# A hybrid scan and mixture-of-experts kernel: a scan unit's setup moved into the unit before it

## The chip, the cores and the metric

The kernel runs on one core of a Trainium2 chip. The metric is the time of one execution on the device in microseconds, with the median of three runs for the kernel before. Lower is better. The engines are named as in the profile: PE is TensorE (PEld its weight loads), DVE is VectorE, ACT is ScalarE, POOL is GpSimd, SP is SyncE.

## What is computed

Two layers of a diffusion backbone over 256 context and 256 latent tokens of width 1024. Each layer has a mixer and a mixture of 64 experts. The change touches only the mixer's scans, three groups of heads that run in both directions over the tokens, and here above all the gated DeltaNet (a triangular solve per chunk) and HGRN2 (decayed scores).

```python
def _gdn_scan(q, k, v, g, beta, s0):
    gam = jnp.cumsum(to_chunks(g), axis=-1)
    decay = _masked_exp(gam[..., :, None] - gam[..., None, :], incl)
    kb = kc * bc[..., None]
    a_strict = jnp.where(strict, jnp.einsum('bchtk,bchsk->bchts', kb, kc) * decay, 0.0)
    lhs = a_strict + jnp.eye(CHUNK, dtype=a_strict.dtype)
    rhs = jnp.concatenate([vc * bc[..., None], kb * jnp.exp(gam)[..., None]], axis=-1)
    sol = lax.linalg.triangular_solve(lhs, rhs, left_side=True, lower=True, unit_diagonal=True)
    ...
def _hgrn2_scan(q, logf, k, v, s0):
    ...
        w = _masked_exp(b[:, :, None] - b[:, None, :], causal)
        att = jnp.einsum('bthk,bshk,btshk->bhts', qc, kc, w)
```

Context tokens read only context; each latent scan starts from the final context state of its direction. In the last layer the context's outputs are not wanted, only its states.

## The kernel before

The mixer of a layer runs as 8 **units** (`UNITS`): four chunks of 128 tokens, each in two directions, alternating. A unit's four DeltaNet heads, four HGRN heads and eight Mamba (SSD) heads are worked on together. In layer 0 all units are wanted. In layer 1 units 0 to 3 are context: they make states but no outputs, and this document calls them **short**; units 4 to 7 are wanted.

Each engine has its own program, in an order written out by hand, and the engines wait for each other by counting semaphores. The steps that matter, with the names in the code:

- TensorE makes a unit's **key decays** (`decays(u, Mg, ...)`) and **key products** (`key_products`). ScalarE exponentiates the decays into `Eg` (`e_gdn`); VectorE multiplies both and beta into the triangular matrix `AT` (`keys`) and the query matrix (`queries`).
- ScalarE copies the diagonal **quarters** of `AT` (`own_quarters`, L1080). GpSimd cuts 8x8 blocks out of them (`own_blocks`), TensorE **replicates** these (`repeats`), and VectorE inverts the blocks by forward **substitution** (`own_inverse`: a copy of `unit8`, seven rounds of a product and a subtraction, one last product with `blk`).
- From these blocks the inverse `W` is doubled in three rounds (`MID`) and one last one. In a round TensorE makes two product sets, ScalarE copies the first to SBUF (`half_copy`) and VectorE subtracts the second from `W` (`w_next`). GpSimd makes the level masks that a round reads (`masked`). The first round starts with **turns** (transposes) of the blocks.
- HGRN's scores come in seven levels: GpSimd makes level differences (`hgrn_levels`, L745) and multiplies them (`levels_mul`), ScalarE exponentiates them (`states`), TensorE multiplies (`h_products`, four sets of **score products**), VectorE copies each set under a mask (`h_levels`, L1513, the **masked copies**), and the next set waits for that.
- For SSD, ScalarE builds decay steps, TensorE sums them (**wide decays**, `decays(u, Ms, ...)`), ScalarE exponentiates (`E`), VectorE masks the scores (`scores`) a unit later, and TensorE and VectorE make outputs and state (`ssd_outputs`, `ssd_new_state`, `ssd_out`, `ssd_state`). `xdt` and `xw` are the SSD inputs that GpSimd weights.
- State updates on VectorE: `hgrn_state`, `gdn_end`, `ssd_state`. The **readouts** of the DeltaNet state wait for `hgrn_state` (PSUM banks).

VectorE's helpers record nearly all its operations at a few lines (L1238, L1241, L1247), so that its instructions are told apart by shape. Matmuls stand at L1881 and transposes at L1885; in fp32 one matmul leaves two records.

## Time and profile before

| | |
|---|---|
| median of 3 runs | 2752.66 us (2750.4 to 2753.8) |
| profiled execution | 2754.93 us |
| its span | 2753.1 us |
| PE / DVE / ACT / POOL busy in the span | 87% / 42% / 24% / 22% |
| mean granted TensorE clock | 0.929 |
| scans of layer 0 | about 310 to 640 us |
| scans of layer 1 | about 1748 to 2040 us |

A busy share is an average over the whole program, most of which are matmuls over expert weights that the change leaves alone. The granted clock is a share of 2.4 GHz: 1.00 is that level, 0.50 is 1.2 GHz, and what lies between is a stretch in which it changed. In a timeline row, the bracket gives the engine's idle time before the instruction and what ended it.

### The profile page before, as it was taken

The numbers are of one execution on the slowest core, as the hardware profiler recorded it, in microseconds if no ns is written. First come the engines' busy times: TensorE is split into PE (matmuls) and PEld (weight loads), VectorE is DVE, ScalarE is ACT, GpSimd is POOL, SyncE is SP. The second block draws the span as 40 slices with busy tenths as digits, with TensorE's granted clock in tenths as the row PEclk, the third lists the DMA queues.
The fourth block names the chain that finished last, engine by engine and source line by source line (L and its number), as shares of the span: only waits on it lengthen the run. The fifth ranks groups of instructions, "written<-read, shape, count | busy, mean of one in ns | idle before, by whom it ended". The sixth has DMA issues, their size and how long they took to land.

```text
span 2753.1 us, 44355 instructions
## 1 busy us (share of the span) xinstructions
PE 2387.2 (87%) x14316; PEld 1576.4 (57%) x14317; DVE 1169.9 (42%) x2831; ACT 660.1 (24%) x1223; POOL 617.2 (22%) x740
## 2 busy tenths in 40 slices
PE   5999788888889999899996898777878899999996
PEld 2446677777645555555554345566776555555553
DVE  4442366666423333333333352455653333333333
ACT  2116343432301111111111215423321111111111
POOL 0000354550002222222221000124420122222221
PEclk9999888889989999999998899877889999999998
DMA  6652300002539999999996342100026899999995
GB/s 255 239 183 68 44 1 1 1 1 79 234 105 364 360 357 350 327 346 339 363 334 191 135 170 75 37 1 1 1 67 254 305 366 371 386 355 366 374 366 171
DMA packets 187950, 574.19 MB, mean 209 GB/s; under 512 B 55774, under 2 KB 99110, under 8 KB 148902
## 3 DMA queue, kind: packets, MB, share of 16 engines
q1 hardware_dynamic: 162982, 520.48, 50.9%
q0 software_dynamic: 24832, 51.97, 8.1%
q8 instruction: 76, 1.25, 0.2%
q14 instruction: 60, 0.49, 0.1%
HBM read 554.89 MB, written 53.15 MB: 221 GB/s over the span
## 4 chain that ended last, share of the span: by engine, by line
PE 63%; DMA 13%; DVE 10%; issue 5%; POOLq 2%; ACT 2%; DVEq 2%; SPq 1%; ACTq 1%; POOL 0%
PE ps L1881 58%; DMA featT<-ffn_rows,idx_in 8%; PE ps L1885 5%; DVE R L1238 3%; DMA R<-ffn_rows,idx_in 3%; DVE R L1513 1%; POOLq L828 1%; DMA R<-in_exp_up 1%; ACT R L916 1%; DVE R L1241 1%; POOLq L669 1%; DVEq L1235 1%; ACT L916 1%; ACTq L913 1%; DVEq L1567 1%
## 5 line engine op out<-in xcount | busy, mean ns | idle before, releaser
L1881 PE MATMUL ps<-R 128*64 128x256 f32 (+7 forms) x8848 | 1397.2, 386 | 56.1 <-DVEq L1567 19.1
L1881 PEld LDWEIGHTS ps<-R 128*64 128x64 f32 (+3 forms) x8848 | 856.3, 164 | 465.2 <-issue 250.8
L916 ACT ACTIVATE R<-ps 128x256 f32<-128x256 f32 (+3 forms) x339 | 153.4, 453 | 990.6 <-PE ps L1881 898.4
L1881 PE MATMUL ps<-featT,ring 128*128 128x512 f32 (+1 forms) x768 | 315.1, 567 | 0.3 <-issue 0.3
L1238 DVE TENSOR_TENSOR R<-R,ps 128x256 f32<-128x256 f32 (+2 forms) x208 | 122.2, 588 | 426.6 <-ACT R L916 366.3
L1881 PEld LDWEIGHTS ps<-featT,ring 128*128 128x128 f32 x768 | 148.2, 197 | 163.4 <-issue 158.6
L1241 DVE TENSOR_SCALAR R<-ps,idx_out 128x512 f32<-128x512 f32 x128 | 96.1, 751 | 274.3 <-PE ps L1881 274.3
L1247 DVE COPY R<-ps 128x512 f32<-128x512 f32 (+2 forms) x280 | 153.7, 549 | 129.6 <-PE ps L1885 101.8
L852 POOL DMA_INDIRECT ffn_sum_odd<-R,idx_out x64 | 103.9, 1623 | 442.3 <-issue 294.5
L852 POOL DMA_INDIRECT ffn_sum_even<-R,idx_out x64 | 94.7, 1480 | 472.4 <-DVE idx_in L1238 354.7
L916 ACT ACTIVATE R<-ps,idx_out 128x512 f32<-128x512 f32 x128 | 88.0, 687 | 384.6 <-PE ps L1881 384.6
L1885 PE MATMUL ps<-ident,featT 128*128 128x128 f32 x864 | 117.8, 280 | 43.9 <-DMA featT<-ffn_rows,idx_in 33.0
L1881 PE MATMUL ps<-ring,R 128*128 128x128 f32 (+3 forms) x688 | 147.3, 350 | 8.4 <-ACT R L916 3.3
L1885 PE MATMUL ps<-ident,R 128*128 128x128 f32 x648 | 113.4, 294 | 45.4 <-DVE R L1238 28.1
L1885 PEld LDWEIGHTS ps<-ident,featT 128*128 128x128 f32 x864 | 93.7, 141 | 85.4 <-DMA featT<-ffn_rows,idx_in 49.8
L821 POOL DMA_INDIRECT featT<-ffn_rows,idx_in x96 | 94.8, 988 | 201.6 <-issue 201.6
L1881 PEld LDWEIGHTS ps<-ring,R 128*128 128x128 f32 (+1 forms) x688 | 115.1, 208 | 29.5 <-issue 19.5
L745 POOL TENSOR_TENSOR R<-R 128x256 f32<-128x256 f32 x84 | 49.5, 620 | 353.0 <-DVEq L1471 350.3
L1176 ACT ACTIVATE R<-ps 128x512 f32<-128x512 f32 x128 | 76.4, 597 | 194.9 <-PE ps L1885 194.9
L1881 PE MATMUL ps<-ring,featT 128*128 128x256 f32 x512 | 115.0, 385 | 1.0 <-issue 1.0
L1885 PEld LDWEIGHTS ps<-ident,R 128*128 128x128 f32 x648 | 72.6, 147 | 66.3 <-DVE R L1238 29.8
L1881 PEld LDWEIGHTS ps<-ring,featT 128*128 128x128 f32 x512 | 98.6, 194 | 17.4 <-issue 4.0
(215 smaller groups left out, 1973.3 us busy)
## 6 DMA issues: line engine op xcount, KB each, us to landing
R<-in_exp_gate SPq DMA_DIRECT2D x128, 1024.0 KB, 9.8
R<-in_exp_up SPq DMA_DIRECT2D x128, 1024.0 KB, 19.4
R<-in_exp_down SPq DMA_DIRECT2D x128, 1024.0 KB, 18.5
R<-in_w_mod SPq DMA_DIRECT2D x48, 1024.0 KB, 7.8
ring<-in_w_in SPq DMA_DIRECT2D x30, 1024.0 KB, 5.3
ring<-in_w_out SPq DMA_DIRECT2D x4, 1024.0 KB, 6.8
R<-in_w_out SPq DMA_DIRECT2D x4, 1024.0 KB, 6.5
ffn_sum_odd<-zero SPq DMA_DIRECT2D x6, 512.0 KB, 8.9
```

The costliest lines, as they stand in the source:

```text
L669: pool.drain()
L745: ins = G.tensor_tensor(e7[:, j, :].rearrange("p (n w) -> p n w", w=w), v, v[:, :, mid:mid + 1].to_broadcast([P, 2 * P // w, w]), ALU.subt ...
L821: pool.indirect_dma_start(xg[s][0:n, :], None, f_dram, bass.IndirectOffsetOnAxis(idxG[s][0:n, 0:1].bitcast(U32), 0), bounds_check=TOK - 1, ...
L828: wide = pool.value_load(more[0:1, at_], min_val=0, max_val=1)
L852: pool.indirect_dma_start((acc_dram, acc_odd)[s % 2], bass.IndirectOffsetOnAxis(idxS[s][0:n, 0:1].bitcast(U32), 0), oe[s % 2][0:n, :], Non ...
L916: do(C.activation(out_, in_, func, **kw), name)
L1176: do(C.activation(xgT[b][:, 0:4, :].rearrange("p k t -> p (k t)"), ps[:, 0, :], ACT.Identity), "xt_sb")
L1238: do(V.tensor_tensor(out_, a, b, op), name)
L1241: do(V.tensor_scalar(out_, a, s1, s2, op0, *(() if op1 is None else (op1,))), name)
L1247: do(V.tensor_copy(out_, in_), name)
L1881: return MM(out_, lhsT, rhs, start=start, stop=stop)
L1885: return nc.tensor.transpose(out_, in_, ident[0:k, 0:k])
```

## The change

Most of a unit's setup moves into the unit before it, one step ahead. TensorE makes the next unit's key decays right after the readouts (before: in the second round) and its key products in the first round (before: in the third). ScalarE prepares the decay steps two units ahead and copies the quarters in the second round (before: after the last copy of the inverse). GpSimd cuts the blocks and makes the first mask before its SSD inputs. TensorE replicates in the third round (before: at the unit's end), and VectorE runs the substitution for the next unit behind the third subtraction and the SSD outputs. In return the SSD work of the predecessor comes later: score masking, outputs and state, one round each. `Eg` gets a third buffer, since it now lives longer. No arithmetic is added. The diff, cut:

```diff
--- before.py
+++ after.py
@@ -245,7 +245,7 @@
-        Eg = X[:, 0, :].rearrange("p (b h t) -> p b h t", b=2, h=HH)
+        Eg = [*(X[:, 0, q * HH * P:(q + 1) * HH * P].rearrange("p (h t) -> p h t", h=HH) for q in range(2)), cut(HH, P)]
@@ -778,27 +778,28 @@
                         wait("at_ready", 2 * u + 2, l)
-                        do(G.tensor_tensor(Eg[:, u % 2, :, :], Eg[:, u % 2, :, :], tri[:, d, :].unsqueeze(1).to_broadcast([P, HH, P]), ALU.mult))
+                        do(G.tensor_tensor(Eg[u % 3][:, :, :], Eg[u % 3][:, :, :], tri[:, d, :].unsqueeze(1).to_broadcast([P, HH, P]), ALU.mult))
+                    if u + 1 < U:
+                        own_blocks(u + 1)
+                        if wanted:
+                            wait("h_ps", (un - 1) * 4 + 1, l)
+                        hgrn_levels(u + 1, (0, 1))
+                        masked(u + 1, 0)
                     if wanted:
...
                         do(G.tensor_tensor(by_head(xdt[:, :]), xs(c), heads(dt_[:, c, d, 0:HS]), ALU.mult))
+                    if u + 1 < U:
+                        if wanted:
+                            wait("h_ps", (un - 1) * 4 + 2, l)
+                        hgrn_levels(u + 1, (2, 3))
                     if i < NT - 1:
...
                     if u + 1 < U:
-                        wait("at_ready", 2 * u + 3, l)
-                        if wanted:
-                            wait("h_ps", (un - 1) * 4 + 1, l)
-                        hgrn_levels(u + 1, (0, 1))
-                        own_blocks(u + 1)
-                        masked(u + 1, 0)
                         masked(u + 1, 1)
-                        if wanted:
-                            wait("h_ps", (un - 1) * 4 + 2, l)
-                        hgrn_levels(u + 1, (2, 3))
                         if wanted:
@@ -1095,6 +1096,7 @@
                 e_gdn(0)
+                do(steps(Mg, 1, range(HS, NDEC)), "m_ready")
                 own_quarters(0)
@@ -1108,16 +1110,18 @@
                     f(eb[:, :], bh[:, :], ACT.Exp, "eb_ready")
+                    if u + 1 < U:
+                        e_gdn(u + 1)
                     for a in range(MID):
...
                         if a == 0:
-                            if u + 1 < U:
-                                steps(Mg, u + 1, range(HS, NDEC))
+                            if u + 2 < U:
+                                steps(Mg, u + 2, range(HS, NDEC))
                             act.drain().then_inc(S["m_ready"], 1)
...
                             if u + 1 < U:
-                                e_gdn(u + 1)
+                                own_quarters(u + 1)
                             if wanted:
@@ -1125,9 +1129,7 @@
                     wait("p_ps", (u + 1) * NP, l)
-                    f(Pm[hi, :, 0:HD], ps[hi, 1, 0:HH * HD].rearrange("p (h t) -> p h t", h=HH), ACT.Identity, "p_sb")
-                    if u + 1 < U:
-                        own_quarters(u + 1)
+                    f(Pm[hi, :, 0:HD], ps[hi, 2, 0:HH * HD].rearrange("p (h t) -> p h t", h=HH), ACT.Identity, "p_sb")
                     wait("q_ps", (u + 1) * NQ, l)
@@ -1607,15 +1609,13 @@
                 queries(0)
+                own_inverse(0)
                 for u, (i, d, c) in enumerate(UNITS):
...
                         hgrn_out(u - 1)
-                    own_inverse(u)
-                    if u:
                         hgrn_state(u - 1)
-                        scores(u - 1)
                     gdn_rhs(u)
@@ -1627,20 +1627,24 @@
                         gdn_end(u - 1)
-                        ssd_out(u - 1)
-                    w_next(u, 1)
-                    if wanted:
-                        h_levels(u, 0)
-                    if u:
-                        ssd_state(u - 1)
                     if more_:
...
                         keys(u + 1)
+                        queries(u + 1)
+                    w_next(u, 1)
+                    if u:
+                        scores(u - 1)
+                    if wanted:
+                        h_levels(u, 0)
                     w_next(u, 2)
+                    if u:
+                        ssd_out(u - 1)
+                    if more_:
+                        own_inverse(u + 1)
                     if wanted:
                         h_levels(u, 1)
-                    if more_:
-                        queries(u + 1)
+                    if u:
+                        ssd_state(u - 1)
                     if wanted:
@@ -2126,7 +2130,7 @@
-                        ins = mm(ps[:, 5, HW + q * HD:HW + (q + 1) * HD], Eg[:, u % 2, q, :], vn[:, q * HD:(q + 1) * HD])
+                        ins = mm(ps[:, 5, HW + q * HD:HW + (q + 1) * HD], Eg[u % 3][:, q, :], vn[:, q * HD:(q + 1) * HD])
@@ -2150,7 +2154,6 @@
                         h_state(u - 1)
-                        ssd_scores(u - 1)
@@ -2168,6 +2171,15 @@
                     ins.then_inc(S["gks_ps"], 1)
+
+                    if more_:
+                        wait("at_ready", 2 * u + 2, l)
+                        if outs(l, u - 1) if u else 0:
+                            wait("e_ssd", outs(l, u - 1), l)
+                        if u > 1:
+                            wait("ssd_sb", 2 * u - 2, l)
+                        wait("m_ready", 2 * u + 1 if u else 2, l)
+                        decays(u + 1, Mg, HH, 6).then_inc(S["pre_ps"], 1)
@@ -2183,19 +2195,6 @@
                             ends(u - 1)
-                        if a == 1 and more_:
-
-                            wait("at_ready", 2 * u + 2, l)
-                            if u:
-                                wait("ssd_sb", 2 * u - 1, l)
-                            wait("m_ready", 2 + 2 * u, l)
-                            decays(u + 1, Mg, HH, 6).then_inc(S["pre_ps"], 1)
-                        if a == 2 and more_:
-                            wait("e_gdn", u + 2, l)
-                            if u:
-                                wait("ssd_sb", 2 * u, l)
-                            key_products(u + 1, 0)
-                            key_products(u + 1, 1).then_inc(S["pre_ps"], 1)
@@ -2205,37 +2204,46 @@
-                        if a == 0 and u:
-                            ssd_outputs(u - 1)
+                        if a == 0 and more_:
+                            wait("e_gdn", u + 2, l)
+                            key_products(u + 1, 0)
+                            key_products(u + 1, 1).then_inc(S["pre_ps"], 1)
                         if a == 1:
+                            if u:
+                                wait("at_ready", min(2 * u + 4, 2 * U), l)
+                                ssd_scores(u - 1)
                             if wanted:
...
                                 h_products(u, 0)
+                        if a == 2:
                             if u:
-                                ssd_new_state(u - 1)
-                        if a == 2 and wanted:
-                            wait("h_cp", (un - 1) * 4 + 1, l)
-                            h_products(u, 1)
+                                ssd_outputs(u - 1)
+                            if more_:
+                                repeats(u + 1)
+                            if wanted:
+                                wait("h_cp", (un - 1) * 4 + 1, l)
+                                h_products(u, 1)
...
                     for q in range(HH):
-                        ins = mm(ps[hi, 1, q * HD:(q + 1) * HD], AT[u % 2][lo, q, hi], Wu[lo, 0, q, lo])
+                        ins = mm(ps[hi, 2, q * HD:(q + 1) * HD], AT[u % 2][lo, q, hi], Wu[lo, 0, q, lo])
                     ins.then_inc(S["p_ps"], 1)
-                    if wanted:
-                        wait("h_cp", (un - 1) * 4 + 2, l)
-                        h_products(u, 2)
+                    if u:
+                        ssd_new_state(u - 1)
                     wait("p_sb", (u + 1) * (NP + 1) - 1, l)
...
                     if wanted:
+                        wait("h_cp", (un - 1) * 4 + 2, l)
+                        h_products(u, 2)
                         wait("h_cp", (un - 1) * 4 + 3, l)
                         h_products(u, 3)
-                        wait("m_ready", 3 + 2 * u, l)
-                        wait("at_ready", 2 * u + 4, l) if more_ else wait("ssd_sb", 2 * u, l)
+                        wait("m_ready", 4 + 2 * u, l)
+                        wait("ssd_sb", 2 * u, l)
                         decays(u, Ms, HS, 6).then_inc(S["ssd_pre"], 1)
@@ -2246,8 +2254,6 @@
                         ins.then_inc(S["ke_ps"], 1)
-                    if more_:
-                        repeats(u + 1)
                     h_out(u)
```

VectorE, from the third subtraction of a wanted unit to the next unit's first state update. In the rows, `R<-ps,R 128x4x7` is the first product of the substitution, `R<-R,blk` its last, `R<-lev,ps` a masked copy. Before:

```order
L1238 TENSOR_TENSOR ring<-ring,ps 128x2x256 [waits q_ps] x2
L1513 COPY_PREDICATED R<-lev,ps 128x64x4 [waits h_ps]
L1513 COPY_PREDICATED R<-lev,ps 128x32x8
L1464 SCALAR_TENSOR_TENSOR X<-ps,R,X 128x128 x4
L1513 COPY_PREDICATED R<-lev,ps 128x16x16 [waits h_ps]
...
L1238 TENSOR_TENSOR featT<-featT,ps 128x256 [waits ho_ps]
L1247 COPY R<-unit 128x32
L1238 TENSOR_TENSOR R<-ps,R 128x4x7 [waits pre_ps]
...
L1238 TENSOR_TENSOR R<-R,blk 128x512 [waits vn_ps]
L1535 SCALAR_TENSOR_TENSOR R<-R,hdec,ps 64x64 [waits hs_ps]
```

And with the change:

```order
L1240 TENSOR_TENSOR ring<-ring,ps 128x2x256 [waits q_ps] x2
L1240 TENSOR_TENSOR R<-ps,R 128x512 [waits ssd_ps]
...
L1249 COPY R<-unit 128x32
L1240 TENSOR_TENSOR R<-ps,R 128x4x7 [waits pre_ps]
...
L1240 TENSOR_TENSOR R<-R,blk 128x512 [waits vn_ps]
L1515 COPY_PREDICATED R<-lev,ps 128x64x4 [waits h_ps]
L1515 COPY_PREDICATED R<-lev,ps 128x32x8
L1568 SCALAR_TENSOR_TENSOR R<-R,ps 128x64 [waits st_ps]
...
L1515 COPY_PREDICATED R<-lev,ps 128x16x16 [waits h_ps]
```

The SSD outputs and the whole substitution moved from elsewhere to between the third subtraction and the second masked copies; the queries (`X<-ps,R,X`) left this place for an earlier one.

GpSimd, from the query mask of a wanted unit to its end. `R<-R,blkq` starts the blocks, `R<-R,lev` is a level mask, L745 a level difference, and `R<-R 128x512` is `xdt` or `xw`. Before:

```order
L781 TENSOR_TENSOR X<-X,tri 128x512 [waits at_ready]
L785 TENSOR_TENSOR R<-R 128x512
L789 TENSOR_TENSOR R<-R 128x512
L745 TENSOR_TENSOR R<-R 128x256 [waits at_ready,h_ps]
L745 TENSOR_TENSOR R<-R 128x256
L720 TENSOR_TENSOR R<-R,blkq 128x128 [waits dq_sb]
...
L714 TENSOR_TENSOR R<-R,lev 128x512 [waits at_ready,p_ps]
L714 TENSOR_TENSOR R<-R,lev 128x512 [waits p_ps]
L745 TENSOR_TENSOR R<-R 128x256 [waits h_ps]
L745 TENSOR_TENSOR R<-R 128x256
L745 TENSOR_TENSOR R<-R 128x256 [waits h_ps]
```

And with the change:

```order
L720 TENSOR_TENSOR R<-R,blkq 128x128 [waits dq_sb]
...
L714 TENSOR_TENSOR R<-ring,lev 128x512 [waits at_ready,p_ps]
L791 TENSOR_TENSOR R<-R 128x512 [waits ssd_ps]
L745 TENSOR_TENSOR R<-R 128x256 [waits h_ps]
L745 TENSOR_TENSOR R<-R 128x256
L799 TENSOR_TENSOR R<-R 128x512 [waits st_ps]
L714 TENSOR_TENSOR R<-ring,lev 128x512 [waits p_ps]
L745 TENSOR_TENSOR R<-R 128x256 [waits h_ps]
```

The blocks and the first mask come earlier; two differences, the state's weighted input and the second mask now stand behind TensorE's SSD outputs, score products and new state.

## Rows read from the trace of the kernel before

**Rows 1.** Timeline, ScalarE, L1080 alone: start us, us, engine, line, operation

```profile
350.01 1.26 ACT L1080 ACTIVATE R<-R 32x128 f32<-32x128 f32 x4
...
598.33 1.26 ACT L1080 ACTIVATE R<-R 32x128 f32<-32x128 f32 x4
...
1780.28 1.26 ACT L1080 ACTIVATE R<-R 32x128 f32<-32x128 f32 x4
...
1872.95 1.26 ACT L1080 ACTIVATE R<-ring 32x128 f32<-32x128 f32 x4
```

**Rows 2.** Windows: us, busy (records) of PE PEld DVE ACT POOL, PEclk, DMA, GB/s

```profile
350.01:598.33 248.32, 203.89 (x1632) 190.45 (x1632) 160.08 (x439) 92.97 (x204) 126.19 (x203) 0.86 0.00 1
1780.28:1872.95 92.67, 65.24 (x417) 58.08 (x418) 48.60 (x153) 25.57 (x69) 24.30 (x32) 0.78 0.00 1
1872.95:1994.32 121.37, 95.61 (x724) 88.17 (x724) 74.14 (x203) 45.47 (x102) 62.69 (x101) 0.82 0.00 1
```

**Rows 3.** Timeline, TensorE, layer 0, turn from unit 2 to 3

```profile
433.70 1.24 PE L1881 MATMUL ps<-R 64*128 64x64 f32 x16 [0.77 <-DVEq L1518]
434.87 3.57 PE L1881 MATMUL ps<-tri,ring 128*128 128x128 f32 x16
...
445.53 1.11 PE L1885 MATMUL ps<-ident,R 128*128 128x128 f32 x4 [3.33 <-DVE R L1238]
```

**Rows 4.** Timeline, VectorE: unit 2's first subtraction, the substitution, unit 3's first subtraction

```profile
412.63 0.69 DVE L1238 TENSOR_TENSOR ring<-ring,ps 128x512 f32<-128x512 f32 x1 [1.24 <-PE ps L1881]
...
440.90 0.26 DVE L1247 COPY R<-unit 128x32 f32<-128x32 f32 x1
...
444.79 0.69 DVE L1238 TENSOR_TENSOR R<-R,blk 128x512 f32<-128x512 f32 x1
...
453.47 0.69 DVE L1238 TENSOR_TENSOR R<-R,ps 128x512 f32<-128x512 f32 x1 [1.27 <-PE ps L1881]
```

**Rows 5.** Timeline, GpSimd and ScalarE at the same turn

```profile
438.17 2.95 POOL L745 TENSOR_TENSOR R<-R 128x256 f32<-128x256 f32 x5 [0.26 <-issue]
...
438.69 1.49 ACT L916 ACTIVATE R<-ps 128x256 f32<-128x256 f32 x2 [5.35 <-PE ps L1885]
...
441.77 3.94 ACT L916 ACTIVATE R<-R 128x1792 f32<-128x1792 f32 x3 [1.60 <-POOLq L752]
...
445.80 1.31 ACT L916 ACTIVATE R<-ps 128x256 f32<-128x256 f32 x3
```

**Rows 6.** Windows of TensorE at the same turn: us, busy (records), granted clock, DMA

```profile
445.00:447.00 2.00, 1.29 (x5) 0.50 0.00 0
451.00:453.00 2.00, 2.00 (x16) 0.82 0.00 0
```

**Rows 7.** VectorE inside unit 2 (window: us, busy), and the score masking (timeline)

```profile
412.50:433.56 21.06, 16.24 (x39) 1.00 0.00 1
...
446.93 0.43 DVE L1238 TENSOR_TENSOR ps<-ps,tri 128x256 f32<-128x256 f32 x1 [0.19 <-issue]
...
447.43 1.22 DVE L1238 TENSOR_TENSOR R<-R,ps 128x1024 f32<-128x1024 f32 x1
```

**Rows 8.** Timeline: GpSimd's weighted input; GpSimd beside the substitution of a short unit

```profile
463.71 1.04 POOL L789 TENSOR_TENSOR R<-R 128x512 f32<-128x512 f32 x1 [5.57 <-PE ps L1881]
...
1816.28 1.26 POOL L714 TENSOR_TENSOR R<-ring,lev 128x512 f32<-128x512 f32 x1 [0.25 <-issue]
...
1816.50 1.07 DVE L1238 TENSOR_TENSOR R<-R 128x24 f32<-128x24 f32 x1
...
1818.77 0.17 DVE L1238 TENSOR_TENSOR R<-R 128x16 f32<-128x16 f32 x1
```

**Rows 9.** Timeline of a short unit: last subtractions, turns, SSD state update

```profile
1808.05 1.47 DVE L1238 TENSOR_TENSOR R<-R,ps 128x512 f32<-128x512 f32 x2
...
1821.22 1.12 PE L1885 MATMUL ps<-ident,ring 128*128 128x128 f32 x4 [2.98 <-DVE ring L1238]
...
1834.63 1.62 DVE L1566 SCALAR_TENSOR_TENSOR R<-R,ps 128x64 f32<-128x64 f32 x8 [0.18 <-PE ps L1881]
```

More of the change, by code:

```diff
@@ L371, in build @@
             ("tok_ps", NT), ("tok_d", NT), ("tok_a", NT), ("s_init", 1),
-            ("m_ready", 1 + 2 * U), ("pre_ps", 3 * U), ("e_gdn", U), ("at_ready", 2 * U), ("nt_ready", U * (MID + 1)),
+            ("m_ready", 2 + 2 * U), ("pre_ps", 3 * U), ("e_gdn", U), ("at_ready", 2 * U), ("nt_ready", U * (MID + 1)),
             ("dq_sb", U), ("p_ps", U * NP), ("p_sb", U * (NP + 1)), ("q_ps", U * NQ), ("t_ready", NQ * U),
@@ L1070, in e_gdn @@
                     wait("pre_ps", 3 * u + 1, l)
-                    f(Eg[:, u % 2, :, :].rearrange("p h t -> p (h t)"), ps[:, 6, :], ACT.Exp, "e_gdn")
+                    f(Eg[u % 3][:, :, :].rearrange("p h t -> p (h t)"), ps[:, 6, :], ACT.Exp, "e_gdn")
                 def own_quarters(u):
@@ L1464, in keyed @@
                         V.scalar_tensor_tensor(out_[:, q, :], ps[:, 7 - q % 2, at_ + (q // 2) * P:at_ + (q // 2 + 1) * P],
-                                               beta[:, c, d, q:q + 1], Eg[:, u % 2, q, :], ALU.mult, ALU.mult)
+                                               beta[:, c, d, q:q + 1], Eg[u % 3][:, q, :], ALU.mult, ALU.mult)
                 def keys(u):
@@ L1474, in queries @@
                     if UNITS[u][2] in live:
-                        keyed(u, Eg[:, u % 2, :, :], HW)
+                        keyed(u, Eg[u % 3][:, :, :], HW)
                     dve.drain().then_inc(S["at_ready"], 1)
@@ L2104, in ssd_new_state @@
                         wait("ssd_sb", 2 * u + 1, l)
-                        wait("at_ready", 2 * u + 4, l)
+                        wait("at_ready", min(2 * u + 6, 2 * U), l)
                         wait("kw_ready", u + 1, l)
```

## The prediction

> **What bounds the kernel now.** I first looked for the stretch that the diff touches. It is the two scans; their pace shows in ScalarE's copies of the quarters, which run once per unit [rows 1]. From 350.01 to 598.33 us there are six periods of layer 0, so 41.4 us each. From 1780.28 to 1872.95 us there are three periods of layer 1 whose chunk is context and not wanted ("short" units), 30.9 us each. The windows between those marks [rows 2] say what limits them: no DMA to speak of, TensorE busy for 203.9 of 248.3 us at a mean granted clock of 0.86, and for 65.2 of 92.7 us at 0.78; VectorE busy for 160 of 248 us. No engine is full, so the period is a ring of waits, and part of TensorE's busy time is work at the lower clock level.
>
> Then the timeline of one wanted unit, the turn from unit 2 to unit 3 of layer 0. TensorE's last score products of unit 2 end where the eight wide decays begin, at 434.87 us; after the rest of its work it stands idle for 3.33 us until the substitution's last VectorE write, and starts the turns at 445.53 us [rows 3]. VectorE's substitution is a chain of 16 dependent instructions from 440.90 to 445.48 us, so 4.58 us for little data [rows 4]. Beside it, GpSimd makes its level differences from 438.17 us and ScalarE exponentiates them from 441.77 to 445.71 us [rows 5]. **Two chains end together there**: the substitution at 445.48 and ScalarE at 445.71 us. Taking away the first alone would give little; what matters is that the second is also freed, which the change does by giving GpSimd the quarters and masks earlier.
>
> The idle time also costs clock: after it the granted clock is 0.50, the 1.2 GHz level, and it is back at 2.4 GHz only in the window from 451 us on [rows 6].
>
> Measured from the wide decays, the first subtraction of the next unit's inverse comes at 453.47 us, so the **seam** takes 18.6 us; from the same subtraction of unit 2 (412.63) to those decays, the **inside** takes 22.2 us [rows 3, 4]. Together 40.8 us, a usual period.
>
> **The seam after the change.** From the end of the score products: GpSimd has only the last three of its five differences left (2.95 us for five, so 1.8 us) and one more of that size, 2.4 us in all. ScalarE first has its end copy and the wide exponential (1.49 us) behind the wide decays. Those are 16 records; they took 3.57 us at 1.2 GHz, so 1.8 us at 2.4 GHz, or 0.11 us a record [rows 3, 5]. So ScalarE is free at 3.7 us, exponentiates until 7.7 us (3.94), and has made two of its three next copies (1.31 us for three) at 8.6 us [rows 5]. TensorE needs 8 + 12 + 8 records until half of the first product pair is there, 3.1 us, and a latency or two: 12.3 us against 18.6. **The seam gains 6.3 us.** The readouts' wait for VectorE's state update (about 1 us) is covered by ScalarE's chain; so are the four key decays that now stand here.
>
> **The inside after the change.** The order shown above puts on VectorE, between the first subtraction and the last score products, everything that was there (16.24 us busy [rows 7]), plus the score masking that came from the seam (0.43 and 1.22 us [rows 7]), plus the whole substitution (4.58 us). That is 22.5 us of work in strict order. Some sixteen gaps of about 0.08 us between dependent instructions add 1.4 us, a wait for TensorE's outputs ahead of the second half 0.7 us, and the last score products 1.3 us: 25.9 us against 22.2. **The inside loses 3.7 us**, since VectorE becomes its bound. TensorE must stand idle here: its second score products wait for the masked copies that are now behind the substitution, and I expect a new gap of 5 to 8 us there.
>
> Two costs come on top.
> - **GpSimd against VectorE.** The substitution used to meet a nearly idle GpSimd. It now meets two differences (0.59 us each), the state's weighted input (1.04 us) and a level mask (1.26 us), 3.5 us in all, because the products that release them come just before. In a short unit the trace shows what this does: a subtraction of 24 elements issued beside a mask of GpSimd took 1.07 us and ended with it, where its neighbour took 0.17 us [rows 8]. Bounds: nothing, if they slip past each other, and 3.5 us. I take 2.5, since each mask or input instruction costs its length less some 0.2 us. The Trainium skill, "SBUF — State Buffer", section "Who interferes with whom", says that a VectorE instruction with two SBUF inputs and a GpSimd instruction that reads SBUF exclude each other for the whole instruction; the subtractions are such. The row agrees. By the rule taken in full the cost is the upper end of 3.5 us and the forecast below would be 9 us higher.
> - **The clock.** The new gap is longer than the 3.33 us after which the clock fell, so the second and third score products and part of the wide decays run at 1.2 GHz. At worst 0.6 us for the second (VectorE's state update covers the rest), 1.2 for the third and 1.8 for the decays, 3.6 us; at best nothing. I take 2.2.
>
> A wanted unit in steady state: -6.3 + 3.7 + 2.5 + 2.2 = **+2.1 us, slower** (bounds -2.6 to +4.5). There are nine such units: six in layer 0, three in layer 1. Together +19 us (-23 to +41).
>
> **The ends of the scans gain.** Layer 0's first unit has no predecessor's work in VectorE's way: I take -3 us. The last unit of each layer has no successor to substitute for: the seam's 6.3 us less the score masking leaves about -4 us each. Together -11 us (-16 to -4).
>
> **The short units gain most.** Between the end of the last subtractions (1809.52 us) and the turns (1821.22 us) lie 11.7 us in which quarters, blocks, replication and substitution run one after the other, with TensorE idle for 2.98 us at the end [rows 9]. Now only the substitution (5.4 us here, with the lock) and two state updates (1.62 us for the larger [rows 9], under 3 together) remain between: some 4 us less, and 2 us less inside, where the state update and a wait for key products leave the way: -6 us each (-2.5 to -8), four units: -24 us (-32 to -10).
>
> POOL's and ScalarE's moved steps (mask, input, quarters, key steps) I cost at nothing on their own: they lie beside VectorE's chain, which is longer. The third mask buffer adds no instruction. No DMA moves. If VectorE's chain were shorter than I think, ScalarE's quarters would be late next.
>
> **Sum.** +19 - 11 - 24 = -16 us. The profiled execution took 2754.9 us (span 2753.1), the median of the runs is 2752.7; the difference of 0.1% is within what three runs scatter, so I apply the sum to the median: **2737 us**, 0.6% faster. About 0.2% (5.5 us) is what a measurement of this kernel can tell from no change.
>
> **Rivals.**
> - *The substitution starves TensorE* (slower). Place: VectorE's order, substitution ahead of the masked copies. Price: the lock at its 3.5 us, the clock at its 3.6 us, and the low level lasting over some 12 of the next first round's 28 records (0.11 us more each, 1.3 us): +5.8 us a wanted unit, +52 - 11 - 24 = +17 us, about **2770 us**. It decides from +3.9 us a unit on, where the nine units eat the 35 us of the others. For it: the new gap is longer than the old one and VectorE has no slack inside. Against: the seam still gains 6 us. Chance 0.24.
> - *The work fits* (much faster). GpSimd's instructions miss the substitution and the clock holds: -2.6 us a unit, -23 - 11 - 24 = -58 us, **2695 us**. For it: TensorE's full-clock work in a unit is far below the period. Against: the same TensorE products release GpSimd and the substitution. Chance 0.18.
> - *The change does not do what it says*: the wait only changes its place, from the turns to the score products, at +3.9 us a unit or thereabouts; **2753 us**, within 0.2%. Chance 0.16.
> - The forecast, a gain of 6 to 35 us: 0.42.
>
> So faster 0.60, within 0.2% 0.16, slower 0.24. The range takes in most of the two outer cases: 2700 to 2768 us. The likeliest case's own range is 2718 to 2747 us.
>
> **What would show it.** Right: the 3.3 us wait for the substitution before the turns is gone; the seam is near 12 us; a new TensorE wait of 5 us or more stands before the second score products; subtractions of the substitution last up to a mask's length; wanted periods of 40 to 45 us and short ones near 25. Wrong: wanted periods under 39 us, or short ones unchanged; a new wait at the replication or at the key decays; or VectorE idle inside the unit.

## The result and the profile after

The changed kernel takes **2774.8 us** (median of 5 runs, 2766.6 to 2784.4) beside 2753.8 us for the kernel before: a ratio of 1.0080, 95% interval 1.0053 to 1.0108. It is **slower by 0.8%**. The forecast was 2737 us and faster, with a range up to 2768 us: the sign is wrong, and the time lies outside the range. The profiled execution took 2774.77 us, 19.8 us more than that of before.

First the windows of the changed kernel over the six units of layer 0 that answer to [rows 2] (from the wide decays of unit 0 to those of unit 6; columns as there):

```profile
361.91:627.73 265.82, 200.62 (x1634) 183.22 (x1632) 172.22 (x439) 91.80 (x200) 130.87 (x203) 0.85 0.00 1
```

A wanted unit takes 44.3 us where it took 41.3. TensorE's busy time is 3 us less than in [rows 2], so the loss is waiting. VectorE's busy time grew by 12 us with the same 439 instructions, so the instructions became longer. Where the time went is read from the wide decays and the turns on TensorE. Timeline of TensorE, changed kernel (start us, us, engine, line, operation): start of the scan of layer 0, then the wide decays of units 0, 6 and 7; in layer 1 the start, the turns of units 0 and 4, and the wide decays of units 4 and 7.

```profile
310.66 1.96 PE L1885 MATMUL ps<-tri,ring 128*128 128x128 f32 x8 [2.22 <-ACT ring L1067]
361.91 3.68 PE L1885 MATMUL ps<-tri,ring 128*128 128x128 f32 x16
627.73 3.78 PE L1885 MATMUL ps<-tri,ring 128*128 128x128 f32 x16
661.53 3.78 PE L1885 MATMUL ps<-tri,ring 128*128 128x128 f32 x16
...
1787.81 1.12 PE L1889 MATMUL ps<-ident,ring 128*128 128x128 f32 x4 [5.00 <-DVE ring L1240]
1887.73 1.12 PE L1889 MATMUL ps<-ident,ring 128*128 128x128 f32 x4 [2.70 <-DVE ring L1240]
1922.54 3.33 PE L1885 MATMUL ps<-tri,ring 128*128 128x128 f32 x16
2013.28 3.78 PE L1885 MATMUL ps<-tri,ring 128*128 128x128 f32 x16
2047.92 3.77 PE L1885 MATMUL ps<-tri,ring 128*128 128x128 f32 x16
```

The same rows of the kernel before:

```profile
311.01 1.34 PE L1881 MATMUL ps<-tri,ring 128*128 128x128 f32 x8 [2.22 <-ACT ring L1066]
354.28 2.93 PE L1881 MATMUL ps<-tri,ring 128*128 128x128 f32 x16
601.96 3.64 PE L1881 MATMUL ps<-tri,ring 128*128 128x128 f32 x16
635.62 3.78 PE L1881 MATMUL ps<-tri,ring 128*128 128x128 f32 x16
...
1763.17 1.11 PE L1885 MATMUL ps<-ident,ring 128*128 128x128 f32 x4 [4.99 <-DVE ring L1238]
1883.98 1.11 PE L1885 MATMUL ps<-ident,ring 128*128 128x128 f32 x4 [3.58 <-DVE ring L1238]
1915.87 3.75 PE L1881 MATMUL ps<-tri,ring 128*128 128x128 f32 x16
1997.94 3.67 PE L1881 MATMUL ps<-tri,ring 128*128 128x128 f32 x16
2031.62 3.78 PE L1881 MATMUL ps<-tri,ring 128*128 128x128 f32 x16
```

Differences of these starts, beside the terms of the prediction:

| stretch | before | after | measured | forecast |
|---|---|---|---|---|
| layer 0, start to unit 0's wide decays | 43.27 | 51.25 | **+8.0** | -3 |
| layer 0, six wanted units | 247.68 | 265.82 | **+18.1** (3.0 each) | +12.6 (2.1 each) |
| layer 0, last unit | 33.66 | 33.80 | **+0.1** | -4 |
| layer 1, four short units (turns to turns) | 120.81 | 99.92 | **-20.9** | -24 |
| layer 1, three wanted units (turns of 4, wide decays of 6) | 113.96 | 125.55 | **+11.6** | +6.3 |
| layer 1, last unit | 33.68 | 34.64 | **+1.0** | -4 |
| sum | | | **+17.9** | -16 |

The other 1.9 us of the 19.8 lie outside these stretches. (These rows come from one execution of each kernel; the medians lie 21.0 us apart.) The short units did nearly what was forecast. The wanted units lost more than forecast, and the ends of the scans did not gain at all.

The turn from unit 3 to 4 of layer 0 in the changed kernel (timeline of VectorE, GpSimd and TensorE) shows the mechanism:

```profile
464.81 0.69 DVE L1240 TENSOR_TENSOR R<-R,ps 128x512 f32<-128x512 f32 x1 [1.60 <-PE ps L1885]
...
481.72 0.44 DVE L1249 COPY R<-unit 128x32 f32<-128x32 f32 x1
...
484.13 1.26 POOL L714 TENSOR_TENSOR R<-ring,lev 128x512 f32<-128x512 f32 x1 [0.34 <-issue]
484.15 1.27 DVE L1240 TENSOR_TENSOR R<-R 128x20 f32<-128x20 f32 x1
...
487.45 0.69 DVE L1240 TENSOR_TENSOR ring<-R,blk 128x512 f32<-128x512 f32 x1
488.35 0.92 DVE L1515 COPY_PREDICATED R<-lev,ps 128x256 f32<-128x256 int32 x2 [0.20 <-issue]
...
489.40 1.97 PE L1885 MATMUL ps<-R 64*128 64x64 f32 x16 [6.24 <-DVEq L1520]
...
494.63 3.78 PE L1885 MATMUL ps<-tri,ring 128*128 128x128 f32 x16
...
501.25 0.60 PE L1889 MATMUL ps<-ident,ring 128*128 128x128 f32 x4
```

The turns no longer wait. Instead TensorE waits 6.24 us for the masked copies that stand behind the substitution. (The set of score products that waits here is the third of four; the prediction called it the second, by the copies that release it.) The substitution, 481.72 to 488.14 us, takes 6.4 us instead of 4.6, and a subtraction of 20 elements lasts as long as GpSimd's mask beside it. The seam (451.08, the wide decays of unit 2, to 464.81) is 13.7 us instead of 18.6, the inside (464.81 to 494.63) 29.8 instead of 22.2. Over the six units the means are 14.0 instead of 18.5 us for the seam and 30.3 instead of 22.8 us for the inside.

### The profile page after: what moved, and what is told of

It is laid out like the page before. It is cut to its first block, busy times and chain, and to the rows that moved or that the text cites. A ratio compares the mean times of both kernels' runs of the same rounds, so it can differ in the third digit from the quotient of the medians.

```text
span 2773.1 us, 44349 instructions
## 1 busy us (share of the span) xinstructions
PE 2385.4 (86%) x14316; PEld 1569.0 (57%) x14317; DVE 1194.2 (43%) x2831; ACT 660.6 (24%) x1223; POOL 624.3 (23%) x740
## 4 chain that ended last, share of the span: by engine, by line
PE 60%; DMA 14%; DVE 12%; issue 5%; ACT 4%; POOLq 2%; DVEq 2%; SPq 1%; ACTq 1%; POOL 0%
PE ps L1885 54%; DMA featT<-ffn_rows,idx_in 8%; PE ps L1889 5%; DVE R L1240 4%; DMA R<-ffn_rows,idx_in 3%; ACT R L917 3%; POOLq L829 1%; DMA R<-in_exp_up 1%; DVE featT L1240 1%; DVE R L1515 1%; DVE R L1243 1%; DVEq L1237 1%; ACT L917 1%; ACTq L914 1%; DVE h L1240 0%
## 5 line engine op out<-in xcount | busy, mean ns | idle before, releaser
L1885 PE MATMUL ps<-ring,R 128*128 128x128 f32 (+3 forms) x688 | 140.0, 336 | 9.7 <-ACT R L917 3.3
L745 POOL TENSOR_TENSOR R<-R 128x256 f32<-128x256 f32 x84 | 56.1, 692 | 390.6 <-DVEq L1473 285.1
L1889 PE MATMUL ps<-ident,R 128*128 128x128 f32 x648 | 111.2, 290 | 19.5 <-DMA R<-ffn_rows,idx_in 12.3
L1885 PEld LDWEIGHTS ps<-ring,R 128*128 128x128 f32 (+1 forms) x688 | 106.9, 194 | 32.8 <-issue 22.4
L1240 DVE TENSOR_TENSOR R<-R 128x256 f32<-128x256 f32 (+11 forms) x178 | 84.8, 476 | 70.5 <-ACT R L917 55.9
```

Source lines behind the costliest of these rows:

```text
L745: ins = G.tensor_tensor(e7[:, j, :].rearrange("p (n w) -> p n w", w=w), v, v[:, :, mid:mid + 1].to_broadcast([P, 2 * P // w, w]), ALU.subt ...
L1240: do(V.tensor_tensor(out_, a, b, op), name)
L1885: return MM(out_, lhsT, rhs, start=start, stop=stop)
L1889: return nc.tensor.transpose(out_, in_, ident[0:k, 0:k])
```

## The experiments

The theory (A) after the two traces: the substitution, ahead of the masked copies, keeps TensorE waiting in every wanted unit that has a successor, the first one too. Rivals: the wait only changes its place (B); GpSimd's lock or the clock carry the loss, wherever the substitution stands (C). Every experiment edits the changed kernel, and every ratio is to the kernel before, run again beside it (its medians were 2753.8 to 2756.6 us, so differences of a few us between medians of two experiments say little; the spans of units in the traces say more).

**1. The substitution at the end of VectorE's unit.**

```diff
                         ssd_out(u - 1)
-                    if more_:
-                        own_inverse(u + 1)
...
                         h_levels(u, 3)
+                    if more_:
+                        own_inverse(u + 1)
```

> Edit: the substitution for the next unit moves from ahead of the second masked copies to behind the last ones, at the end of VectorE's unit; everything else stays as in the changed kernel. Theory A (the substitution ahead of the masked copies starves TensorE): the 6 to 7 us gap before the second score products goes, the substitution then lies beside the wide decays and SSD products, a wanted unit of layer 0 takes 36 to 39 us (44.3 in the changed kernel, 41.4 before), short units stay near 21 us; in all 2690 to 2715 us, under both kernels. Theory B (the wait only changes its place: what the substitution costs inside it costs again at the turns): wanted units of 41 to 44 us, 2745 to 2775 us. Theory C (the loss comes from the GpSimd and clock costs of the deeper pipeline, whatever the substitution's place): wanted units stay at 43 us or more, 2765 to 2780 us.

Measured: 2707.0 us (2698.9 to 2712.6), ratio 0.9824 (0.9797 to 0.9852). Theory A. Timeline of VectorE and TensorE, layer 0, from unit 2's wide decays on:

```profile
428.30 3.38 PE L1885 MATMUL ps<-tri,ring 128*128 128x128 f32 x16
...
429.95 0.43 DVE L1249 COPY R<-unit 128x32 f32<-128x32 f32 x1 [0.17 <-issue]
...
434.02 0.69 DVE L1240 TENSOR_TENSOR R<-R,blk 128x512 f32<-128x512 f32 x1
434.77 0.66 PE L1889 MATMUL ps<-ident,R 128*128 128x128 f32 x4
...
442.14 0.69 DVE L1240 TENSOR_TENSOR R<-R,ps 128x512 f32<-128x512 f32 x1 [1.19 <-PE ps L1885]
...
465.20 3.78 PE L1885 MATMUL ps<-tri,ring 128*128 128x128 f32 x16
```

The substitution now runs while TensorE makes the wide decays and the products behind them, and the turns follow without a wait. The seam is 13.8 us, as in the changed kernel; the inside 23.1 us, 0.9 more than before. Six units take 226.2 us (352.90 to 579.09): 37.7 each.

**2. The substitution at the unit's head, as before.**

```diff
                 queries(0)
-                own_inverse(0)
...
                     if u:
                         hgrn_out(u - 1)
+                    own_inverse(u)
+                    if u:
                         hgrn_state(u - 1)
...
                         ssd_out(u - 1)
-                    if more_:
-                        own_inverse(u + 1)
```

> Edit: one part undone: VectorE runs a unit's own substitution at the head of the unit again, behind the predecessor's HGRN output, as in the kernel before; the rest of the change stays. Theory A (its place ahead of the masked copies is the loss): as with the substitution at the end of the unit, but it now also waits for TensorE's HGRN output product, so 1 to 2 us a wanted unit more: 37 to 41 us a unit, 2700 to 2730 us. Theory B (the wait only changes its place): the gap before the turns is back at 3 us or more, wanted units of 41 to 44 us, 2745 to 2775 us.

Measured: 2751.7 us (2741.4 to 2759.1), ratio 0.9988 (0.9973 to 1.0004): no difference from before. Theory A allowed 2730 us at most; this is theory B's case. Six units take 255.5 us (352.82 to 608.27), 42.6 each. The timeline of VectorE and TensorE:

```profile
445.20 0.42 DVE L1240 TENSOR_TENSOR featT<-featT,ps 128x256 f32<-128x256 f32 x1 [2.85 <-PE ps L1884]
...
445.70 0.19 DVE L1249 COPY R<-unit 128x32 f32<-128x32 f32 x1
...
450.22 1.11 PE L1888 MATMUL ps<-ident,R 128*128 128x128 f32 x4 [3.66 <-DVE R L1240]
```

The two places differ by one instruction, the HGRN output, which waits 2.85 us for TensorE; behind it the substitution ends 9.3 us after the wide decays (440.89), and the turns wait 3.66 us, about as in the kernel before [rows 3]. The seam is back at 18.0 us (first subtraction at 458.89). So the earlier quarters, blocks and replication gain nothing in a wanted unit by themselves (42.6 us against 41.3 before); the seam's gain comes only when the substitution leaves this place.

**3. One place later inside.**

```diff
                         ssd_out(u - 1)
-                    if more_:
+                    if more_ and not wanted:
                         own_inverse(u + 1)
...
                         ssd_state(u - 1)
+                    if more_ and wanted:
+                        own_inverse(u + 1)
                     if wanted:
                         h_levels(u, 2)
```

> Edit: as the changed kernel, but in wanted units the substitution stands one place later, behind the second masked copies and the SSD state update, ahead of the third masked copies. Theory A (any place inside costs the same: VectorE works in strict order and is the bound from the first subtraction to the last set of score products): the gap moves from before the third set of score products to before the fourth and is 5 to 7 us there, a wanted unit takes 43 to 45 us, 2765 to 2785 us. Rival (it is this one place that hurts, since GpSimd's differences and TensorE's third set hang on the copies behind it): a unit of 39 to 42 us, 2725 to 2750 us.

Measured: 2756.1 us (2752.6 to 2765.8), ratio 1.0002 (0.9987 to 1.0016). Between the theories: the gap moved as theory A said (TensorE row below), but a unit takes 42.7 us (612.63 less 356.31, over six), 1.6 less than in the changed kernel.

```profile
475.65 0.76 DVE L1249 COPY R<-unit 128x32 f32<-128x32 f32 x1
...
481.96 2.08 PE L1887 MATMUL ps<-R 64*128 64x64 f32 x16 [6.78 <-DVEq L1520]
```

Here the substitution takes 5.0 us (475.65 to 480.69) instead of 6.4: of GpSimd's instructions it meets only the mask, in its first copy. Over the six units it takes 4.7 us on average, in the changed kernel 6.2, so this is nearly all of the 1.6 us.

**4. GpSimd's mask moved away from the substitution.**

```diff
                     if u + 1 < U:
-                        masked(u + 1, 1)
                         if wanted:
...
                         hgrn_levels(u + 1, (4, 5, 6))
+                        masked(u + 1, 1)
```

> Edit: GpSimd makes the level mask that ran beside the substitution (1.26 us) later, behind the last level differences; nothing else moves. If GpSimd's reads lock the substitution out: the subtraction of 20 elements that took 1.27 us takes about 0.2, the substitution 5.2 to 5.5 us instead of 6.4, a wanted unit about 1 us less, in all 2760 to 2768 us. Rival (what ends the substitution is not GpSimd): no row gets shorter, 2775 us; or the next GpSimd instruction moves up into the place of the mask and takes the same toll, 2775 us with another instruction beside the slow subtraction.

Measured: 2767.9 us (2762.0 to 2771.0), ratio 1.0041 (1.0026 to 1.0056). As expected in the rows, a little less in the unit: the subtraction of 20 elements takes 0.18 us, the substitution 5.3 us, six units 43.6 us each instead of 44.3.

```profile
485.29 0.18 DVE L1240 TENSOR_TENSOR R<-R 128x20 f32<-128x20 f32 x1
```

**5. The first unit alone.**

```diff
-                    if more_:
+                    if more_ and (u or not wanted):
                         own_inverse(u + 1)
...
                         h_levels(u, 3)
+                    if more_ and wanted and not u:
+                        own_inverse(u + 1)
```

> Edit: as the changed kernel, but in the first unit of layer 0 alone the substitution for the next unit moves to the end of VectorE's unit; every other unit keeps it ahead of the second masked copies. Tests the step of the prediction on the ends of the scans. Theory A (the first unit carries its successor's substitution like every other wanted unit, and had no seam to gain it back from): from the start of the scan to that unit's wide decays 42 to 44 us instead of 51.3, the six units behind it unchanged at 44 us each, in all 7 to 9 us less than the changed kernel, 2764 to 2769 us. Rival (the first unit is late for the work that was brought into it: key decays, key products, quarters, queries of the next unit): it stays at 49 us or more, 2773 to 2777 us.

Measured: 2770.4 us (2769.2 to 2774.2), ratio 1.0063 (1.0047 to 1.0078). Theory A on the unit: from the start (310.76) to its wide decays (354.86) 44.1 us. The six units behind it take 266.4 us (to 621.30), where the changed kernel has 265.8: what unit 0 gained is not lost again there. The median fell by 4.3 us, less than the 7 to 9 expected; with runs of the changed kernel 18 us apart it can't tell the two. TensorE in experiment 5:

```profile
310.76 1.65 PE L1887 MATMUL ps<-tri,ring 128*128 128x128 f32 x8 [2.22 <-ACT ring L1067]
354.86 3.78 PE L1887 MATMUL ps<-tri,ring 128*128 128x128 f32 x16
621.30 3.78 PE L1887 MATMUL ps<-tri,ring 128*128 128x128 f32 x16
```

Unit 0 in the changed kernel, VectorE and TensorE:

```profile
337.43 0.69 DVE L1240 TENSOR_TENSOR ring<-ring,ps 128x512 f32<-128x512 f32 x1 [1.25 <-PE ps L1885]
...
348.11 1.07 DVE L1249 COPY R<-unit 128x32 f32<-128x32 f32 x1
...
351.95 1.27 DVE L1240 TENSOR_TENSOR R<-R 128x16 f32<-128x16 f32 x1
...
356.70 1.97 PE L1885 MATMUL ps<-R 64*128 64x64 f32 x16 [6.18 <-DVEq L1520]
```

The substitution of unit 1 stands in unit 0 as in every other, here 7.3 us long (348.11 to 355.44), and TensorE waits 6.18 us behind it.

**6. Filling the first wait.** 24 matmuls ahead of the third set of score products:

```diff
+                    if wanted and more_:
+                        for _ in range(24):
+                            mm(ps[:, 2, 2 * P:3 * P], ident[:, :], tri[:, 0, :])
                     if wanted:
                         wait("h_cp", (un - 1) * 4 + 2, l)
```

> Edit: 24 matmuls whose result nobody reads are added behind the last inverse product of each wanted unit that has a successor, so that TensorE is busy in the gap before the second score products; they run inside the 6 to 7 us in which it waits for VectorE. If the clock term is real (TensorE falls to 1.2 GHz in the gap and pays for it behind): second and third score products take about 1.1 us each instead of 1.97 and 2.08, the wide decays about 1.9 instead of 3.78; what is on the path of that is 1 to 3.5 us a unit, so 10 to 30 us less: 2745 to 2765 us. Rival (VectorE's chain is the bound alone, TensorE's slower work lies beside it): the records get shorter, the time stays within 5 us of 2775 us.

Measured: 2768.5 us (2762.7 to 2778.5), ratio 1.0049 (1.0031 to 1.0067). Not decisive: the third set took 1.11 us, but the clock fell in the next wait and the wide decays kept their 3.78 us; six units take 44.3 us each, as without the fill.

**7. Filling both waits.** 28 matmuls there, and 9 ahead of the fourth set:

```diff
+                    if wanted and more_:
+                        for _ in range(28):
+                            mm(ps[:, 2, 2 * P:3 * P], ident[:, :], tri[:, 0, :])
...
                         h_products(u, 2)
+                    if wanted and more_:
+                        for _ in range(9):
+                            mm(ps[:, 2, 2 * P:3 * P], ident[:, :], tri[:, 0, :])
```

> Edit: as the changed kernel, with 28 matmuls whose result nobody reads ahead of the third set of score products and 9 ahead of the fourth, in each wanted unit that has a successor, so that TensorE is busy in both waits (with the first gap alone filled, the third set took 1.11 us instead of 1.97, but the granted clock fell to 0.50 in the second wait and the wide decays still took 3.78 us). If the clock is a cost on the path: granted clock 1.00 through the wide decays, 1.9 us for them instead of 3.78, TensorE's turns 5.4 us behind their start instead of 6.5, a wanted unit 43.0 to 43.5 us instead of 44.3, 2760 to 2768 us. Rival (slower decays lie beside other work): units stay at 44.3 us, 2768 to 2778 us.

Measured: 2752.9 us (2745.6 to 2758.7), ratio 0.9990 (0.9978 to 1.0002): 22 us less than the changed kernel, more than expected. Windows of TensorE at unit 3's wide decays (us, busy with records, granted clock), first the changed kernel, then this one:

```profile
494.00:496.00 2.00, 2.00 (x14) 0.50 0.00 0
496.00:498.00 2.00, 2.00 (x12) 0.50 0.03 8
```

```profile
486.00:488.00 2.00, 2.00 (x25) 1.00 0.00 0
488.00:490.00 2.00, 2.00 (x22) 1.00 0.00 0
```

Six units take 253.3 us, 42.2 each: in the changed kernel the clock costs 2.1 us a unit. The seam is now 12.3 us (488.21 to 500.51), in all six units.

**8. The place by the kind of unit.**

```diff
-                    if more_:
+                    if more_ and not wanted:
                         own_inverse(u + 1)
...
                         h_levels(u, 3)
+                    if more_ and wanted:
+                        own_inverse(u + 1)
```

> Edit: the substitution for the next unit stands at the end of VectorE's unit in wanted units and keeps the changed kernel's place in the short ones. Theory A (in a short unit nothing of TensorE waits for what stands behind the substitution, and there the earlier place is the better one): the three turns-to-turns periods of short units that the move to the end made 26.9 us long are back at 26.2 us, wanted units keep 37.6 us, in all 2 to 4 us less than with the end place everywhere, 2701 to 2706 us. Rival: the place makes no difference in short units, 2707 us.

Measured: 2703.3 us (2694.4 to 2714.9), ratio 0.9809 (0.9789 to 0.9829). The median lies in the expected range, but it is only 3.7 us under that of experiment 1 and the two intervals overlap, so it doesn't show a gain; and the trace speaks against the reason. The turns come earlier (three periods of 26.0 instead of 26.9 us), but the readouts behind them then wait for VectorE's state update (1.91 us at 1792.50, 0.16 at the same place in experiment 1), and unit 4's wide decays come 145.1 us after the start of the scan, against 142.0 with the end place. What place is best in short units stays open.

**9. VectorE's scans moved out of the inside.**

```diff
+                    if more_:
+                        hgrn_scans(u + 1)
                     w_next(u, 0)
                     if u:
                         gdn_end(u - 1)
                     if more_:
-                        hgrn_scans(u + 1)
                         keys(u + 1)
```

> Edit: as the version with the place chosen by the kind of unit, and VectorE's two cumulative scans for the next unit (1.0 us) move ahead of the first subtraction of the inverse, where VectorE waits 1.2 us for TensorE. Theory A (with the substitution out, VectorE's strict order is still the bound of a wanted unit from the first subtraction to the last score products): the seam stays at 13.8 us, the inside falls by 0.7 to 1 us, a wanted unit takes 36.6 to 37.0 us, in all 7 to 10 us less than without the move, 2694 to 2700 us. Rival (TensorE and ScalarE bound the inside): the unit stays at 37.6 us and the time is unchanged.

Measured: 2694.9 us (2693.0 to 2704.1), ratio 0.9791 (0.9773 to 0.9809). Theory A: six units take 220.3 us (360.36 to 580.66), 36.7 each, 1.0 less than in experiment 8 (37.7) for 1.0 us of moved VectorE work.

**10. The same with the last wait filled** (and the end place in short units too): the 9 matmuls of experiment 7 alone.

> Edit: the substitution at the end of VectorE's unit everywhere, the two cumulative scans ahead of the first subtraction, and 9 matmuls whose result nobody reads in the one wait that is left there (1.86 us before the fourth set of score products, in wanted units with a successor). Theory A (the clock's fall in that wait is what makes the fourth set 2.08 us and the wide decays 3.78 us, and part of it is on the path): granted clock 1.00 there, the wide decays 2.05 us, a wanted unit 1 to 2 us less than the 36.7 us without the fill, 2675 to 2690 us. Rival (with the substitution beside the decays their length is covered by VectorE and ScalarE): 36.5 us a unit, 2692 to 2700 us.

Measured: 2699.2 us (2695.2 to 2701.6), ratio 0.9783 (0.9769 to 0.9798), the same as experiment 9. It differs from that in two things, the fill and the place in short units; the wanted units of layer 0 show the fill alone. The rival: the wide decays take 2.05 us, but a unit takes 37.5 us (224.8 over six), 0.7 more. Timeline of TensorE, then a window:

```profile
474.27 1.07 PE L1890 MATMUL ps<-ident,ring 128*128 128x128 f32 x4 [1.51 <-DVE ring L1240]
...
476.05 2.08 PE L1886 MATMUL ps<-R 128*128 128x128 f32 x8 [0.70 <-DVEq L1545]
```

```profile
476.00:478.00 2.00, 1.95 (x9) 0.50 0.00 0
```

With faster decays TensorE is ready for the turns before the substitution ends; it waits 1.51 us and runs the readouts at the 1.2 GHz level (2.08 us, in experiment 9 1.16), and there nothing covers them: VectorE waits 2.20 us for them (up to 478.16).

Experiments 9 and 10 are the fastest versions, each 2% under the kernel before and 3% under the change.

## Why the prediction was wrong

**The step that failed is "The ends of the scans gain", -11 us.** It reasoned that layer 0's first unit has no predecessor's work in VectorE's way (-3). But that unit carries its successor's substitution in its inside, like every wanted unit with a successor, and has no seam in front of it to be paid from: +8.0. Experiment 5 takes the substitution out of that unit alone, and it is back at 44.1 us (43.3 before). The last units were to gain 4 each: they measured +0.1 and +1.0. In layer 0 the seam ahead of the last unit gained 2.7 us (first subtraction at 642.26 after 627.73, before 619.14 after 601.96), and the inside lost 2.8 us (to 661.53 and 635.62); the predecessor's score masking, 0.43 and 1.22 us, is among what had moved there, and the rest was not taken apart. Ends together +9.1 instead of -11: 20 of the 34 us by which the sum missed; 11 more lie in the wanted units, 3 in the short ones.

**The wanted units, +2.1 forecast, measured +3.0 in layer 0 and 3.9 in layer 1.** Term by term:

- *Seam, -6.3*: right at full clock. Experiment 7 has the 12.3 us of the forecast (-6.2 against the mean of 18.5 before) and reaches it by the chain that was forecast: ScalarE ends the exponentials 7.8 us behind the start of the decays (forecast 7.7). In the changed kernel the mean is 14.0, and these 1.7 us are part of the clock term.
- *Clock, +2.2*: right; 2.1 by experiment 7. Of it 1.7 lie in the seam, where the wide decays stand, for which the forecast had 1.8 at worst.
- *GpSimd against VectorE, +2.5*: somewhat high in the steady unit. The substitution grew from 4.6 to 6.4 us, so +1.8, and by 2.7 us in unit 0. Experiment 4 moves the mask away, and with it go 1.1 us of the substitution. The Trainium skill, "SBUF — State Buffer", section "Who interferes with whom", has such a pair exclude each other for the whole instruction; the subtraction of 1.27 us beside a mask of 1.26 us agrees.
- *Inside, +3.7*: too small. Without lock and clock it is 42.2 less 12.3, so 29.9 us (experiment 7), less 1.8: 28.1 us against the mean of 22.8, +5.3. (With -6.2, +1.8 and +2.1 that makes the +3.0 of layer 0; since the inside is what the other terms leave, the agreement is no test.) The sum took VectorE's 16.24 busy us of [rows 7] and left out that these had 4.8 us of gaps around them (21.06 in all). In the changed kernel VectorE is busy for 22.76 of the 27.67 us between the first subtraction and the end of the third masked copies:

```profile
464.81:492.48 27.67, 22.76 (x56) 0.86 0.00 1
```

That is 4.9 us of gaps, 1.1 of them inside the substitution (5.31 of its 6.42 us are busy), which the forecast's 4.58 us already held. The other 3.8 stand against the 2.1 that the forecast added, and this difference of 1.7 is about the 1.6 by which the term was short.

**The mechanism was right.** VectorE's strict order became the bound of the inside; the new gap of 5 to 8 us stands where it was expected (6.24); the wait before the turns is gone; subtractions last up to a mask's length. Experiments 1 and 9 show the bound from both sides: taking 6.7 us of substitution, lock and gaps out of the inside shortens a unit by 6.6 us (44.3 to 37.7), taking 1.0 us of scans out by another 1.0. In the sum of a unit the errors partly cancel: the lock came out 0.7 lower than its term, the inside 1.6 higher.

**The short units** were right, -20.9 of -24, and in their place: in the changed kernel 6.8 us lie between the end of the last subtractions (1827.39) and the turns of unit 2 (1834.20), 11.7 before [rows 9].

**The rival on the slower side** ("The substitution starves TensorE", 2770 us) had the place and the sign. Its sum did not: it priced a wanted unit at +5.8 (measured 3.3 over the nine) and took the ends as gains. Its deciding point of +3.9 a unit rested on these ends; with them as measured the balance lies at (20.9 - 9.1) / 9 = 1.3 us a unit, so the forecast's own +2.1 already meant slower.

**What stays open**: which place of the substitution is best in short units, why the wanted units of layer 1 lost 3.9 us each and those of layer 0 3.0, what else than the score masking made the inside of the last unit longer, and how much of the 1.9 us outside the scans is scatter.

## What to carry to other kernels

A short dependent chain that is moved under other work belongs where its own engine would wait: here the end of the unit, behind the last copies that TensorE needs and ahead of an instruction that waits for TensorE; one instruction further down it costs 4.9 us a unit (experiment 2), ahead of the second masked copies 6.6 (the changed kernel), both against experiment 1. When an edit is priced per steady unit, write down for the first and the last unit separately which of its moved pieces they hold: the cost of the successor's piece is there without the gain. And an engine whose order becomes the bound is priced by its occupied stretch, gaps included, not by its busy time.

## What the runs showed of the hardware

- Filling a wait can move the lower clock instead of removing it. With the first wait filled (experiment 6) the granted clock fell in the 1.85 us wait behind it; with the last wait filled in experiment 10 it had fallen behind the 1.51 us wait before the turns (0.50 from 476 us on). With both waits ahead of the wide decays filled (experiment 7) it was 1.00 from 480 to 498 us, although two waits of 0.85 and 0.61 us were left.
- Whether the lower clock costs anything depends on the cover: the wide decays at 3.78 instead of 2.05 us are part of 2.1 us a unit in the changed kernel; where the substitution runs beside them (experiment 10), making them 2.05 us gained nothing.
- The copy of 32 elements ahead of the substitution, with one input in SBUF, stretched beside GpSimd too: 0.19 us at 445.70 in experiment 2, 0.44 in the changed kernel, 0.76 in experiment 3 and 1.07 in unit 0.
